# A row pitch of 464 words instead of 450 for the normalised stream, and the identity in another place

### Which function is being tuned?

```python
def short_conv_mixer(h, w_in, conv_w, w_out):
    b, c, u = jnp.split(h @ w_in, 3, axis=-1)
    up = jnp.pad(c * u, ((0, 0), (CONV_WIDTH - 1, 0), (0, 0)))
    conv = sum(conv_w[k] * up[:, CONV_WIDTH - 1 - k: CONV_WIDTH - 1 - k + S] for k in range(CONV_WIDTH))
    return (b * conv) @ w_out
...
h = h + short_conv_mixer(rmsnorm(h, norm_mix[l]), w_a_in[l], conv_w[l], w_a_out[l])
...
hn = rmsnorm(h, norm_mlp[l])
h = h + jnp.square(jax.nn.relu(hn @ w_up[l])) @ w_down[l]
```

### Which lines change?

The two tiles `xn_hi` and `xn_lo` get rows of 464 words, 1,856 bytes or 29 times 64, where 450 words are 1,800 bytes or 28 times 64 and 8 more; the 14 words at the end of a row are never read or written, and all later code sees views of 450 columns. Both tiles together grow by 896 bytes a partition, and all that lies behind them moves up by that. The identity leaves its own 512 bytes behind `ones` and goes to the end of the stream's area, behind `xq_lo`; it is loaded with the panels of the down projection and no longer among the first panels. No matmul, operand shape or other order changes.

```diff
@@ -45,6 +45,7 @@
 STRIP = WINDOW // CLASSES
+PITCH = (COLS + 15) // 16 * 16
@@ -208,8 +209,9 @@
-        xn_hi, at = place("xn_hi", [KC, COLS], F32R, at)
-        xn_lo, x_end = place("xn_lo", [KC, COLS], F32R, at)
+        xn_hi_rows, at = place("xn_hi", [KC, PITCH], F32R, at)
+        xn_lo_rows, x_end = place("xn_lo", [KC, PITCH], F32R, at)
+        xn_hi, xn_lo = (rows[:, :, 0:COLS] for rows in (xn_hi_rows, xn_lo_rows))
@@ -226,7 +228,6 @@
         ones, at = place("ones", [P], F32, at)
-        idn, at = place("idn", [P], F32, at)
@@ -256,6 +257,7 @@
         xq_lo, at = place("xq_lo", [KC, ZONE], F32R, at)
         xq_raw, _ = place("xq_raw", [XQ_PLACES, PANEL], F32, xq_area)
         xq_w_lo, after_xq = place("xq_w_lo", [XQ_PLACES, PANEL], F32R, xq_area)
+        idn, at = place("idn", [P], F32, at)
@@ -431,10 +433,11 @@
             for p in range(EARLY, RAW_RING):
                 load(p)
-                if p == LOOK:
-                    sp.dma_start(idn[:, :], ident).then_inc(idn_ready, 16)
             for p in range(RAW_RING, N_PANELS):
                 load(p)
+                if p == DOWN0 + RAW_RING:
+
+                    sp.dma_start(idn[:, :], ident).then_inc(idn_ready, 16)
```

### What did one profiled run look like?

One profiled execution on the slowest core, in us unless ns is written; L12 is line 12 of the kernel. 1 busy time (PEld: TensorE's weight loads), 2 busy tenths in 40 slices (PEclk: granted clock), 3 DMA queues, 4 the chain that ended last, 5 costly groups with the idle time before them and its releaser, 6 DMA issues.

```text
span 580.5 us, 8782 instructions; the slowest of 8 cores (579.4 to 580.5 us)
## 1 busy us (share of the span) xinstructions
PE 568.2 (98%) x3432; PEld 528.3 (91%) x3432; DVE 404.7 (70%) x562; ACT 294.3 (51%) x415; POOL 48.6 (8%) x59
## 2 busy tenths in 40 slices
PE   7999999999999999999999999999999999999995
PEld 6899999999999999999999999979998887888884
DVE  4998556567786666666444444598778758999983
ACT  4623222224455555554333333375667658878871
POOL 5200000015200000000011111170000000000001
PEclk8999999999999999999999999999999999999998
DMA  8964334344544544545445544489966548999971
GB/s 230 337 199 130 110 109 118 130 122 157 155 140 149 156 147 146 145 146 149 147 154 152 158 149 145 145 256 330 340 187 184 178 146 234 328 345 326 317 262 36
DMA packets 31289, 108.75 MB, mean 187 GB/s; under 512 B 3600, under 2 KB 5136, under 8 KB 31248
## 3 DMA queue, kind: packets, MB, share of 16 engines
q1 hardware_dynamic: 31248, 108.19, 59.7%
HBM read 107.66 MB, written 0.52 MB: 186 GB/s over the span
## 4 chain that ended last, share of the span: by engine, by line
PE 94%; DVE 4%; DMA 1%; ACT 0%; SPq 0%; issue 0%; DVEq 0%; ACTq 0%
PE bank L463 21%; PE bank L466 21%; PE bank L462 21%; PE bank L471 7%; PE bank L473 7%; PE bank L472 7%; PE bank L642 2%; DMA w_raw<-weights 1%; DVE xn_lo L1004 1%; PE bank L644 1%; DVE w_lo L1000 1%; PE score_banks L604 1%; PE bank L696 1%; PE turn_banks L616 1%; DVE w_lo L1034 1%; PE bank L664 1%
## 5 line engine op out<-in xcount | busy, mean ns | idle before, releaser
L1000 DVE TENSOR_TENSOR w_lo<-w_raw,w_hi 128x1024 fp32r<-128x1024 f32 x173 | 210.9, 1239 | 31.3 <-ACT w_hi L786 28.9
L786 ACT CAST w_hi<-w_raw 128x1024 fp32r<-128x1024 f32 x173 | 175.7, 1044 | 27.2 <-PE bank L466 21.1
L462 PE MATMUL bank<-xn_hi,w_hi 128*128 128x320 f32 (+1 forms) x432 | 140.7, 326 | 0.0
L466 PE MATMUL bank<-xn_lo,w_hi 128*128 128x320 f32 (+1 forms) x432 | 140.5, 325 | 0.0
L463 PE MATMUL bank<-xn_hi,w_lo 128*128 128x320 f32 (+1 forms) x432 | 140.1, 324 | 0.0
L466 PE MATMUL bank<-z_lo,w_hi 128*128 128x320 f32 x320 | 98.9, 309 | 0.0
L462 PE MATMUL bank<-z_hi,w_hi 128*128 128x320 f32 x320 | 98.9, 309 | 0.0
L463 PE MATMUL bank<-z_hi,w_lo 128*128 128x320 f32 x320 | 98.9, 309 | 0.0
L462 PEld LDWEIGHTS bank<-xn_hi,w_hi 128*128 128x128 f32 x432 | 81.7, 189 | 2.2 <-issue 0.2
L463 PEld LDWEIGHTS bank<-xn_hi,w_lo 128*128 128x128 f32 x432 | 81.5, 189 | 2.2 <-issue 0.2
L466 PEld LDWEIGHTS bank<-xn_lo,w_hi 128*128 128x128 f32 x432 | 81.1, 188 | 1.8
(11 more groups left out here) (200 smaller groups left out, 838.3 us busy)
## 6 DMA issues: line engine op xcount, KB each, us to landing
w_raw<-weights SPq DMA_DIRECT2D x173, 512.0 KB, 3.6
h_raw<-weights SPq DMA_DIRECT2D x15, 512.0 KB, 8.1
xq_raw<-weights SPq DMA_DIRECT2D x10, 512.0 KB, 8.5
h<-x_t SPq DMA_DIRECT2D x8, 225.0 KB, 7.8
w_raw<-weights SPq DMA_DIRECT2D x4, 256.0 KB, 7.9
gfin<-gain_final SPq DMA_DIRECT2D x1, 512.0 KB, 13.2
out_q<-final SPq DMA_DIRECT2D x2, 192.0 KB, 2.4
far_dist<-dist SPq DMA_DIRECT2D x1, 320.0 KB, 7.8
```

Of the source, the lines that this page charges most:

```text
L462: pe.matmul(out, w_hi[:, hi_slot(p), w], hi[:, k, cols], start=begins, stop=False)
L466: mm = pe.matmul(out, w_hi[:, hi_slot(p), w], lo[:, k, cols], start=False, stop=ends)
L786: act.copy(w_hi[:, hi_slot(p), :], panel_raw(p)).then_inc(hi_done, 1)
L1000: dve.tensor_tensor(panel_lo(p), panel_raw(p), w_hi[:, hi_slot(p), :].bitcast(F32), ALU.subtract).then_inc(lo_done, 1)
```

### How long did it take before?

| what | before |
|---|---|
| time, median of 3 runs | 582.59 us (582.44 to 583.2) |
| span of the profiled execution, slowest core | 580.5 us (cores 579.4 to 580.5) |
| mean granted TensorE clock, core by core | 0.990 to 0.995 of full speed |
| TensorE matmul busy | 568.2 us, 98% |
| VectorE busy | 404.7 us, 70% |
| ScalarE busy | 294.3 us, 51% |
| chain that ended last | PE 94%, DVE 4%, DMA 1% |

### What happened to the run time?

New time over old: 0.9959, so close to no change.

The changed kernel takes 580.51 us (median of 5 runs, 580.1 to 581.01) where the kernel before takes 582.59 us (median of 5, 582.4 to 583.2): ratio 0.9959, 95% interval 0.9948 to 0.997, faster by 2.1 us or 0.4%. The predicted 581.3 us lay 0.8 us above it. All times are medians of fast runs; a few executions in a slower state of the chip, at 605 to 652 us, are left out.

What follows compares the result with a forecast made beforehand. TensorE was taken to bound the kernel where the change acts; 0.9 us (320 columns), 0.35 us (450 columns) and 0 to 0.2 us (identity) gave 1.25 to 1.4 us off, near 581.3 us, between 580.2 and 582.6.

Steps and rivals of the forecast that it cites:

- Only what a matmul itself costs counts: From 20 to 100 us TensorE is busy throughout at full clock, so ScalarE, VectorE and DMA work there is hidden.
- the price of the rows' position: Up projection against down projection: about 0.9 ns a matmul; off 960 matmuls of 320 columns (up and input projections), 0.9 us.
- The 384 matmuls of 450 columns: No aligned twin in the trace; at the same 0.9 ns a matmul they give 0.35 us.
- The rival: 0.9 ns comes from ScalarE and VectorE beside the up projection; the shift brings a clash, about 583.8 us; slower: 0.05.
- Moving the identity: Takes an issue of 0.69 us out of the start, counted as 0 to 0.2 us; its later load costs nothing.
- the shift of all later tiles: Within the rival: tiles moved by 896 bytes bring a new clash on the same matmuls, costing as much, about 583.8 us.
- multiples of 64 bytes are the reason: Up projection rows, seven of eight off such a multiple, cost about 0.9 ns a matmul more than the down projection's aligned rows.

### Why was the prediction right, and what it left out?

The kernel went from 582.59 to 580.51 us, faster as forecast, inside the range of 580.2 to 582.6 us; 581.3 us had been forecast. The main cause is where tiles lie relative to each other modulo 256 bytes, and above all the shift that the larger rows cause: the tiles behind them, among them the ring of places that the weight panels go through, move up by 896 bytes (3 x 256 + 128). With that shift alone, by a gap of 384 bytes (256 + 128) in the kernel before, rows and identity as they were, the kernel took 580.57 us, 2.5 us less than the kernel before beside it (583.05 us). With the rows' new pitch alone, the ring kept at its old place modulo 256, it took 581.63 us, 1.2 us less (582.84 us beside it). The two gains do not add: by the stages behind the start the shift alone takes off 2.4 us, the pitch alone 1.2 us, both together 2.2 us. Next to the shift the pitch gains 0.4 us more in the up projection (113.18 to 112.76 us) and loses 0.5 us in the input projection (93.37 to 93.87 us).

That the forecast lay so near is in part luck. It was made for the rows' alignment; of its 1.3 us the 0.35 us for the matmuls of 450 columns did not come, and 0.69 us came from the second layer, for which nothing had been forecast.

Point by point:

- Only what a matmul itself costs counts, as TensorE is full. Right. TensorE did the same 3,432 matmuls at the full granted clock from 20 to 100 us, and all of the gain behind the start is distance between matmul starts.
- The up projection's matmuls cost 0.9 ns more than those of the down projection, which has the same shape, and this is the price of the rows' position. Right in size for the rows alone. With rows of 464 words and the ring at its old place the up projection went from 114.04 to 113.17 us, 0.87 us off, where 0.7 us had been forecast of its 768 matmuls. The sum of squares in that stage had been put at its 0.7 us of busy time, but matmuls overlap: by starts (157.01 to 157.70 us in the trace of before, with one matmul of 0.15 us in it) it holds the engine 0.54 us. With that, 113.17 us is 146.65 ns a matmul, the pace of the down projection (112.63/768 = 146.65). But this pace is no floor, as the prediction took it to be: in the changed kernel the up projection runs at (112.76 - 0.54)/768 = 146.1 ns.
- The 384 matmuls of 450 columns get the same 0.9 ns, 0.35 us. This term failed. They start 206.2 ns apart on average before and after (14 panels behind the third; the 204 ns of the prediction is ten matmuls at the end of one panel). The 0.27 us that the input projection gained all lie in its panels of 320 columns, from 147.9 to 146.3 ns. With the pitch alone the 450 columns took 205.8 ns, with the gap of 384 bytes alone 204.5 ns.
- The rival: the difference comes from ScalarE and VectorE beside the stage, and the shift costs time. No run bears it out: the gap of 384 bytes, with the same work on both engines, took 0.87 us off the up projection, and the shift gained.
- Moving the identity: 0 to 0.2 us. No gain shows: the time up to the input projection's fourth panel was 27.24 us before and 27.37 us after, while cores of one run differ there by 1.1 us. An effect of 0.2 us could not be seen there.
- The step that failed most: the shift of all later tiles was named only as a possible clash that costs time, in the rival, and was given no term in the sum. It is worth 0.69 us in the second layer, whose up projection fell from 47.67 to 47.12 us in every kernel that had the ring shifted by 128 bytes modulo 256, and stayed at 47.67 us with a gap of 256 bytes, and it adds 0.41 us to the up projection of the first layer (113.17 to 112.76 us). The forecast was too high by 0.8 us: 0.69 us from the second layer and 0.56 us more than forecast in the up projection, less 0.25 us in the input projection and 0.2 us in the start that did not come.
- Also wrong was the reading that multiples of 64 bytes are the reason. With the gap of 384 bytes, rows of 450 words, seven of eight off a multiple of 64, brought the up projection to 113.18 us and the input projection to 93.37 us, together 0.1 us less than the changed kernel. The same rows with the lower part 448 bytes further on took 113.78 and 93.76 us. So the pitch is one way among several to change where a row lies relative to the weights, and the lower rows' place counts as well as the upper rows'.

What it is that lies against what: in the second layer the activations are held in TensorE (tiles `xn1` in the up projection, `z1` in the down projection) and the weights are streamed. Its up projection got faster when the ring moved and the held tile `xn1` stayed. Its down projection hardly changed when held tile `z1` and ring moved together (44.11 to 44.01 us), and went from 44.01 to 44.91 us when the ring moved by 384 bytes and `z1` did not. Neither the ring's own place nor that of `z1` explains this; their distance does. In both stages the fast case is a distance that is a multiple of 256 bytes between the held tile and the ring (medians of 227 ns a matmul of 512 columns), the slow case one that is 128 bytes off (231 to 232 ns).

The traces hold a test of this within one stage. Some of the down projection's lower panels lie outside the ring, in `xq_w_lo`, which never moves: by the programs they are 128 bytes off `z1` modulo 256 in the kernel before, where the ring is 0 off, and 0 off in the changed kernel. Nine steps in each, of which three stream `xq_w_lo` and six the ring, before and after:

```profile
538.07 0.40 PE L472 MATMUL bank<-xq_w_lo,z_hi 128*128 128x512 f32 x1
...
540.13 0.40 PE L472 MATMUL bank<-xq_w_lo,z_hi 128*128 128x512 f32 x1
```

```profile
536.30 0.39 PE L475 MATMUL bank<-xq_w_lo,z_hi 128*128 128x512 f32 x1
...
538.34 0.39 PE L475 MATMUL bank<-xq_w_lo,z_hi 128*128 128x512 f32 x1
```

2.06 against 2.04 us: over all eight cores the matmuls that stream `xq_w_lo` take 234 ns in the kernel before, between neighbours at 227 ns, and 227 ns in the changed kernel. In the up projection, where `xq_w_lo` lies 0 off the held `xn1` in every kernel, they take 226 ns even in the kernel before, whose ring panels take 232 ns. Such neighbours lie 0.2 us apart, while the panel operations of ScalarE and VectorE last 1.0 and 1.2 us each and so run beside both kinds; the pace hangs on what TensorE itself holds and streams. Panels in `h_lo`, 64 or 192 bytes off, took 231 to 232 ns on average where the ring's panels took 227 ns; other distances were not looked into.

Two things stay open. In the first layer, where weights are held and rows streamed, no such simple rule shows. The output and down projections (rows of 1,280 bytes, five times 256) took 28.16 and 112.64 us at a distance of 128 bytes and 28.15 and 112.63 us at 0, against what had been expected. Rows whose place modulo 256 changes from chunk to chunk run at an uneven pace: in the up projection of the changed kernel the step behind the first matmul of a chunk takes 141.7, 144.2 and 149.2 ns in chunks 2 to 4 and again in chunks 6 to 8 (four rows of 1,856 bytes are 29 x 256), while in the down projection it is the same in every chunk, 146.6 ns. Which places are good there was not worked out. And the runs show that the distance counts, not what in the chip makes it count.

The Trainium skill, in "SBUF — State Buffer", section "Specifications (TRN2)", gives lines of 16 bytes with a price for each cross to a new line. Rows of 456 and of 464 words all start on such a line, and the up projection took 113.19 us with one and 112.76 us with the other, so the lines do not account for that difference. The same page of the Trainium skill, section "SBUF: two separate sides", says that on the engines' side only a shared pair of ports causes contention and that TensorE never waits on anyone. No run here tests that against other engines, but TensorE's own two reads, the held and the streamed operand, are not free of each other's place: 0.9 us of the second layer's down projection hung on their distance.

### What carries over to other kernels?

When a kernel is bound by back-to-back matmuls, compare the distance between starts of two stages with the same shape, and take neither for the floor. Here 1.7 ns a matmul in the up projection, 1.3 us in all, were an effect of where tiles lie, and in the second layer the distance between held and streamed tiles modulo 256 bytes set it. Before a change is credited with what it was made for, undo it and keep the shift that it causes in all tiles behind it: here a gap of 384 bytes alone gave the whole gain. Then place tiles on purpose, since any later change of a size can take such a gain away.

### What did the runs show of the hardware that was not expected?

The first layer's stage lengths repeat to 0.01 us from core to core, while the spans of the eight cores of the kernel before differ by 1.1 us, nearly all of it from the start: the first matmul of the input projection's fourth panel came between 26.54 and 27.62 us. So a stage can show an effect of 0.1 us that the median of the times cannot. And a gap of 256 bytes left every stage behind the start within 0.01 us of where it was, while 384 bytes moved three of them by 0.6 to 0.9 us.
